# First gate tiles in quarters through the spatial stage, router products and last sums in another order, and a convolution tile inside attention

## The diff under test

In both layers the three gate tiles of f = 0 are cut into pieces of two 128-row steps (six matmuls each, twelve pieces), which are issued between the transposes, the mean, the spatial products and the spread of the roots. The transposes go ahead of the convolution's mean. The branch products come in the order attention, gMLP, convolution, so their weight chunks are regrouped. The convolution's last input tile (`ca` 3) moves from ahead of `uk` to behind attention's second score, its gate into a place of its own (`csig3`). The router's logits are computed with tokens on partitions, without the copy and the turn of `lgT`. The first hidden product of the experts goes ahead of the blocks' token weights on VectorE. In the last expert block the turn of the last hidden tile goes ahead of a `w2` product, the scatter waits for `y` by halves, and the sums of squares of the last norm are taken in four halves, with the table of the square root loaded ahead of them.

```diff
--- before.py
+++ after.py
...
 LAST_STEPS = [_s for _s in STEPS if _s[0] != "gather" and not (_s[0] in ("a", "g") and _s[1] == NB)]
+LAST_STEPS.remove(("turn", NB - 1, 0))
+LAST_STEPS.insert(LAST_STEPS.index(("w2", NB - 2, 1)), ("turn", NB - 1, 0))
 LAST_CHUNKS = [(*_s, _p) for _s in LAST_STEPS for _p in range(parts_of(_s[0]))]
...
         for t in (kv + conv if L else conv + kv) + [("q0", L), ("q1", L), ("q2", L), ("kr", L)] + [
-                (t, L, i) for i in range(1, 4) for t in ("cg", "ca")]:
+                (t, L, i) for i in range(1, 4) for t in ("cg", "ca")][:-1]:
...
 
+                chunks.append(("ca", L, 3))
+                accs.append(("ca", L, 3))
...
             for key, fed in [(("gate", L, f, b), [("gate", L, f, b)]) for b in range(3)] + [
-                    (("brg", L, f), [("br", L, f, 2)]), (("br", L, f), [("br", L, f, 1), ("br", L, f, 0)])]:
+                    (("br", L, f), [("br", L, f, 1), ("br", L, f, 2)]), (("brg", L, f), [("br", L, f, 0)])]:
                 chunks.append(key)
                 accs += fed
...
+        csig3 = place("csig3", [P, TOK], F32, w1 + 34816)
...
+        last_h, last_l = xgh[:, 0:KQ, :], xgl[:, 0:KQ, :]
+
+        def turned(q, steps):
+            return (last_h, last_l) if q == NB - 1 and steps is LAST_STEPS else (hTh, hTl)
...
-            pool.memset(yh[:].bitcast(F32), 0.0)
-            pool.memset(yl[:].bitcast(F32), 0.0).then_inc(y_lo, 1)
+            for half in range(2):
+                cols = slice(512 * half, 512 * half + 512)
+                pool.memset(yh[:, cols].bitcast(F32), 0.0)
+                pool.memset(yl[:, cols].bitcast(F32), 0.0).then_inc(y_lo, 1)
...
-                for i in (2, 3):
-                    column_tile(("cg", L, i), ah, al, KD, nq)
-                    column_tile(("ca", L, i), ah, al, KD, nq)
+                column_tile(("cg", L, 2), ah, al, KD, nq)
+                column_tile(("ca", L, 2), ah, al, KD, nq)
+                column_tile(("cg", L, 3), ah, al, KD, nq)
...
                 for s in range(len(units) + 4):
                     if s < len(units):
                         scores(s)
+                    if s == 1:
+                        column_tile(("ca", L, 3), ah, al, KD, nq)
                     if 2 <= s <= len(units) + 1:
...
-                stat_bank()
-                for k in range(4):
-                    pe.wait_ge(conv_sum, 4 * L + k + 1)
-                    mm = pe.matmul(STAT[:, 0:nq], ones[:], cacc[:, k, 0:nq], start=(k == 0), stop=(k == 3))
-                mm.then_inc(mean_psum, 1)
-
-                for c in range(nq // P):
-                    if c == 0:
-                        pe.wait_ge(vt_ready, 8 * L + 4)
-                    else:
-
-                        pe.wait_ge(vtok_ready, n.next(vtok_ready))
-                    for i in range(4):
-                        mm = pe.transpose(TB[:, i * P:(i + 1) * P], vT[:, i, c * P:(c + 1) * P], ident[:])
-                    mm.then_inc(vt_psum, 1)
-                pe.wait_ge(vtok_ready, n.next(vtok_ready))
-                pe.wait_ge(layer_landed, 16 * 2 * (L + 1))
-                for i in range(4):
+                pieces = [(b_, k) for b_ in range(3) for k in range(0, KD, 2)]
+
+                def gate_pieces(count):
+
+                    for _ in range(count):
+                        b_, k0 = pieces.pop(0)
+                        key = ("gate", L, 0, b_)
+                        wh, wl = weights(key)
+                        b = acc_bank[ACC[key] % 2] if k0 else bank(key)
+                        for k in range(k0, k0 + 2):
+                            cols = slice(k * P, (k + 1) * P)
+                            mm = mm3(b[:, 0:nq], wh[:, cols], wl[:, cols], ah[:, k, 0:nq], al[:, k, 0:nq],
+                                     k == 0, k == KD - 1)
+                        if k0 == KD - 2:
+                            mm.then_inc(chunk_used, 1)
+
+                def spatial(i):
                     if L or i >= 2:
                         pe.wait_ge(sp_done, 4 * L + i - 1)
                     for c in range(nq // P):
@@ -953,20 +973,48 @@
                                            start=True, stop=True, skip_group_check=True)
                     mm.then_inc(sp_psum, 1)
 
+                for c in range(nq // P):
+                    if c == 0:
+                        pe.wait_ge(vt_ready, 8 * L + 4)
+                    else:
+
...
+                    for i in range(4):
+                        mm = pe.transpose(TB[:, i * P:(i + 1) * P], vT[:, i, c * P:(c + 1) * P], ident[:])
+                    mm.then_inc(vt_psum, 1)
+                    gate_pieces(1)
...
+                stat_bank()
+                for k in range(4):
+                    pe.wait_ge(conv_sum, 4 * L + k + 1)
+                    mm = pe.matmul(STAT[:, 0:nq], ones[:], cacc[:, k, 0:nq], start=(k == 0), stop=(k == 3))
+                mm.then_inc(mean_psum, 1)
+                gate_pieces(1)
+                pe.wait_ge(vtok_ready, n.next(vtok_ready))
+                pe.wait_ge(layer_landed, 16 * 2 * (L + 1))
+                spatial(0)
+                spatial(1)
+                gate_pieces(2)
+                spatial(2)
+                gate_pieces(1)
+                spatial(3)
+                gate_pieces(1)
                 stat_bank()
                 sum_squares(4, lambda k: sq4[:, k, 0:nq], nq)
+                gate_pieces(len(pieces) - 1)
+                spread_roots(nq)
+                gate_pieces(1)
+
                 for f in range(8):
                     for b_ in range(3):
-                        column_tile(("gate", L, f, b_), ah, al, KD, nq)
-                        if (f, b_) == (0, 0):
-                            spread_roots(nq)
+                        if f:
+                            column_tile(("gate", L, f, b_), ah, al, KD, nq)
+                    column_tile(("br", L, f), oh, ol, 4, nq, acc=("br", L, f, 1), signal=part)
                     if f == 0:
                         pe.wait_ge(x_lo, xl_seen + 4)
-                    column_tile(("brg", L, f), gmh, gml, 4, nq, acc=("br", L, f, 2))
-                    column_tile(("br", L, f), oh, ol, 4, nq, off=512, acc=("br", L, f, 1), signal=part)
+                    column_tile(("br", L, f), gmh, gml, 4, nq, off=512, acc=("br", L, f, 2))
                     if f == 0:
                         pe.wait_ge(x_lo, xl_seen + 8)
-                    column_tile(("br", L, f), uch, ucl, 4, nq, acc=("br", L, f, 0))
+                    column_tile(("brg", L, f), uch, ucl, 4, nq, acc=("br", L, f, 0))
...
             for k in range(KD):
                 pe.wait_ge(ft_in, k + 1)
-                mm = pe.matmul(MISC[0:8, 0:LAT], rw[:, k, :], fT[:, k, :], start=(k == 0), stop=(k == KD - 1),
-                               skip_group_check=True)
-            mm.then_inc(log_psum, 1)
+                for t in range(2):
+                    mm = pe.matmul(lg_bank[t][:, 0:EXPERTS], fT[:, k, t * P:(t + 1) * P], rw[:, k, :], start=(k == 0),
+                                   stop=(k == KD - 1), skip_group_check=True)
+            mm.then_inc(lg_psum, 1)
...
-                    if (t, half) == (0, 0):
-                        pe.wait_ge(lgt_ready, 1)
-                        for u in range(2):
-                            mm = pe.matmul(MISC[:, LAT + 8 * u:LAT + 8 * u + 8], lgT[:, u * P:(u + 1) * P],
-                                           ident[0:8, 0:8], start=True, stop=True, skip_group_check=True)
-                        mm.then_inc(lg_psum, 1)
...
             def scatter(it, last):
 
-                pe.wait_ge(y_lo, it * 2 + 1)
                 for m in (3,) if last else range(3):
                     half, t = m // 2, m % 2
+                    if m % 2 == 0:
+
+                        pe.wait_ge(y_lo, it * 2 + (half + 1))
...
+                        th, tl = turned(q, steps)
...
-                            mm = mm3((STAT, MISC)[half][:], hTh[:, k, :], hTl[:, k, :], wh[:, cols], wl[:, cols],
+                            mm = mm3((STAT, MISC)[half][:], th[:, k, :], tl[:, k, :], wh[:, cols], wl[:, cols],
...
@@ -1280,8 +1326,9 @@
                     if i >= 2:
 
                         taken(act, ("ca", L, i - 2))
-                    nc.scalar.activation(csig[:, i % 2, 0:nq], b[:, 0:nq], ACT.Sigmoid).then_inc(free, 1)
-                    round_to(CHUNK[("ca", L, i)] + 2)
+                    nc.scalar.activation(gate_place(i)[:, 0:nq], b[:, 0:nq], ACT.Sigmoid).then_inc(free, 1)
+                    if i < 3:
+                        round_to(CHUNK[("ca", L, i)] + 2)
...
+                        if u == 1:
+
+                            taken(act, ("ca", L, 3))
...
-                round_to(CHUNK[("gu", L, 3)] + 2)
+                def gate_of(f, b_):
+                    b, free = await_acc(("gate", L, f, b_))
+                    nc.scalar.activation(gsig[:, b_, 0:nq], b[:, 0:nq], ACT.Sigmoid,
```

(139 more changed lines are left out.)

12 lines of the change are left out of this document (3 added, 9 removed).

## What the kernel has to compute

```python
zl = split_columns(a_lat @ w_in)      # conv, q, kv, k_rope, gmlp, gate
...
def conformer_conv(z, dw, db, ln_g, ln_b, w_proj):
    a, gate = jnp.split(z, 2, axis=-1)
    u = a * jax.nn.sigmoid(gate)
    u = depthwise_conv(u, dw) + db                  # 31 taps
    u = jax.nn.silu(layer_norm(u, ln_g, ln_b))
    return u @ w_proj

def chunk_gmlp(z, ln_g, ln_b, w_s, b_s, w_proj):
    u, v = jnp.split(jax.nn.gelu(z), 2, axis=-1)
    v = layer_norm(v, ln_g, ln_b).reshape(b, n // 128, 128, 8, 64)
    s = jnp.einsum('gpq,bcqgd->bcpgd', w_s, v) + b_s.T[:, :, None]
    return (u * s.reshape(b, n, 512)) @ w_proj

# token mixer: gates = sigmoid(z_gate + b_gate)
y = (g_conv * br_conv + g_attn * br_attn + g_gmlp * br_gmlp) @ w_out
```

## The kernel as it stood

| what | value |
|---|---|
| median of three runs | 2471.49 us |
| the profiled execution | 2458.57 us, span 2456.5 us |
| TensorE matmuls busy | 2349.0 us, 96% of the span |
| VectorE / ScalarE busy | 1701.2 us (69%) / 1355.3 us (55%) |
| chain that ended last, TensorE's share | 87% |
| spatial stage of layer 0, 285 to 300 us | TensorE busy 12.09 of 15 us, granted clock 0.89 |
| spatial stage of layer 1, 1130 to 1150 us | TensorE busy 16.44 of 20 us, granted clock 0.60 |
| router to first expert block, 1318 to 1345 us | TensorE busy 20.65 of 27 us, granted clock 0.89 |
| the end, 2425 to 2456.5 us | TensorE busy 18.39 of 31.5 us, granted clock 0.81 |

### One profiled run, no edit

One profiled execution on the slowest core, in us unless ns is written; L12 is line 12 of the kernel. 1 busy time (PEld: TensorE's weight loads), 2 busy tenths in 40 slices (PEclk: granted clock), 3 DMA queues, 4 the chain that ended last, 5 costly groups with the idle time before them and its releaser, 6 DMA issues.

```text
span 2456.5 us, 33124 instructions
## 1 busy us (share of the span) xinstructions
PE 2349.0 (96%) x12590; PEld 1920.8 (78%) x12590; DVE 1701.2 (69%) x1796; ACT 1355.3 (55%) x1436; POOL 46.1 (2%) x87
## 2 busy tenths in 40 slices
PE   6999899998999998998997999999999999999997
PEld 4867678876788886867995888888888888888886
DVE  4867644426333336796648888898989898989895
ACT  3455442334222234655556777777777777777773
POOL 0010000011000000010000000000000000000000
PEclk9999999999999999998998999999999999999999
DMA  7243123345423233443655999899999999999892
GB/s 283 95 139 131 54 95 111 105 168 216 130 95 101 94 103 124 167 144 107 191 205 224 373 348 365 348 366 352 361 351 360 350 364 353 361 348 365 344 371 103
DMA packets 103251, 569.05 MB, mean 232 GB/s; under 512 B 11760, under 2 KB 13680, under 8 KB 54640
## 3 DMA queue, kind: packets, MB, share of 16 engines
q1 hardware_dynamic: 91632, 525.72, 57.7%
q0 software_dynamic: 11520, 41.95, 4.7%
HBM read 566.58 MB, written 1.05 MB: 231 GB/s over the span
## 4 chain that ended last, share of the span: by engine, by line
PE 87%; DVE 6%; ACT 3%; issue 2%; SPq 1%; DMA 1%; DVEq 0%; ACTq 0%
PE bank L651 26%; PE bank L653 26%; PE bank L652 26%; PE bank L847 1%; PE bank L869 1%; PE bank L1074 1%; PE bank L1140 1%; PE bank L742 1%; ACT whi L1191 1%; DVE hres L1625 1%; DVE wlo L1566 1%; PE bank L856 1%; DVE cacc L1650 1%; DMA mod_s<-in_mod 1%; PE bank L710 1%
## 5 line engine op out<-in xcount | busy, mean ns | idle before, releaser
L1897 DVE TENSOR_TENSOR elo<-eraw,ehi 128x2048 fp32r<-128x2048 f32 x378 | 862.6, 2289 | 131.7 <-ACT ehi L1243 130.7
L1243 ACT CAST ehi<-eraw 128x2048 fp32r<-128x2048 f32 x378 | 723.3, 1917 | 246.1 <-PE bank L653 241.3
L1566 DVE TENSOR_TENSOR wlo<-raw,whi 128x1024 fp32r<-128x1024 f32 x220 | 269.4, 1225 | 283.6 <-ACT whi L1191 282.6
L651 PE MATMUL bank<-ah,whi 128*128 128x512 f32 (+1 forms) x1088 | 394.6, 363 | 9.9 <-DVE wlo L1566 5.8
L651 PE MATMUL bank<-ehi,xgh 128*128 128x512 f32 x1008 | 399.5, 396 | 1.7 <-DVE xgl L1903 1.2
L652 PE MATMUL bank<-elo,xgh 128*128 128x512 f32 x1008 | 393.4, 390 | 0.0
L653 PE MATMUL bank<-ehi,xgl 128*128 128x512 f32 x1008 | 393.1, 390 | 0.0
L652 PE MATMUL bank<-al,whi 128*128 128x512 f32 (+1 forms) x1088 | 390.4, 359 | 0.0
L653 PE MATMUL bank<-ah,wlo 128*128 128x512 f32 (+1 forms) x1088 | 390.0, 358 | 0.0
L1191 ACT CAST whi<-raw 128x1024 fp32r<-128x1024 f32 x220 | 229.3, 1044 | 80.0 <-PE bank L653 79.0
L651 PEld LDWEIGHTS bank<-ah,whi 128*128 128x128 f32 x1088 | 208.6, 192 | 44.5 <-DVE wlo L1566 7.8
(11 more groups left out here) (267 smaller groups left out, 2653.9 us busy)
## 6 DMA issues: line engine op xcount, KB each, us to landing
eraw<-in_moe SPq DMA_DIRECT2D x378, 1024.0 KB, 5.0
raw<-in_dense SPq DMA_DIRECT2D x220, 512.0 KB, 3.3
mod_a<-in_mod POOLq DMA_DIRECT2D x40, 512.0 KB, 3.6
mod_b<-in_mod POOLq DMA_DIRECT2D x40, 512.0 KB, 7.2
mod_s<-in_mod SPq DMA_DIRECT2D x16, 512.0 KB, 13.4
hres<-in_xT SPq DMA_DIRECT2D x1, 2048.0 KB, 8.2
wsT<-in_wsT SPq DMA_DIRECT2D x2, 512.0 KB, 3.4
out_h<-hres SPq DMA_DIRECT2D x2, 512.0 KB, 2.9
```

Source lines behind the costliest of these rows:

```text
L651: pe.matmul(dst, wh, xh, start=first, stop=False, skip_group_check=True)
L1243: nc.scalar.copy(ehi[c % ESPLIT][:], eraw[c % ERAW][:]).then_inc(e_hi, 1)
L1566: dve.tensor_tensor(wlo[c % SPLIT][:], raw[c % RAW][:], whi[c % SPLIT][:].bitcast(F32), ALU.subtract).then_inc(w_lo, 1)
L1897: dve.tensor_tensor(elo[c % ESPLIT][:], eraw[c % ERAW][:], ehi[c % ESPLIT][:].bitcast(F32), ALU.subtract).then_inc(e_lo, 1)
```

## Timing with the edit

The edit saved 0.5% of the run time.

The changed kernel takes 2457.16 us (median of 8 runs, 2449.36 to 2458.86) against 2470.8 us for the kernel before beside it (8 runs): 13.6 us less, a ratio of 0.995 with the 95% interval 0.9928 to 0.9971. The forecast was 28 us less (2443 us; its five terms add up to 29 us).

A forecast was written before the change was run, and what follows sets the result against it. TensorE, busy for 96% of the span, was taken to bound the kernel, so time is won only where it idles; 8 + 7 + 7 + 5 + 2 = 29 us, from 2471.5 to 2443 us, range 2433 to 2456 us.

The forecast's parts named there:

- five terms: Layer 0's spatial stage 8 us, layer 1's 7, router and first hidden product 7, end 5, attention's start 2.
- the way to the other side: Later mean and ScalarE's extra table load delay the convolution product, keys await norms in both layers: near 2478 us; slower 0.03.
- Layer 0's spatial stage: Gate pieces fill the transposes' copies and the roots, attention product fills the bank wait: 8 us with the lower clock.
- the wait at the gate's bank: Layer 0's spatial stage: TensorE waits 2.6 us for a gate's bank; the attention product now stands there.
- the norm has slack: Layer 0's spatial stage: the mean comes later, behind four pieces, so the convolution's norm shifts, but it had slack.
- Layer 1's spatial stage: Gate's bank costs 4.3 us, last taps 2.6 us, at clock 0.60; pieces half as long there: 7 us.
- Router and first expert block: First hidden product, holding TensorE 5.9 us, put ahead of weights and remainders; with the shorter logits 7 us.
- The shorter way of the logits: Router: counted together with the earlier first hidden product, 7 us for both.
- The end: TensorE waits 5.9 us for squares, table and roots; half the squares, table, turn and half of y hidden: 5 us.
- Attention, forecast 2 us: Attention's start waits 5.6 us; moved tile fills part but no longer covers the norms ahead of the keys: 2 us.

## Afterwards

### Why the prediction was wrong in size

The direction was right, and faster was given 0.93. The size was not: 13.6 us came where 28 us were forecast, and 2457.16 us lies just outside the range that ended at 2456 us. The main cause of what was gained is the cutting of the first gate tiles into pieces: with the tiles left whole and all else changed, the kernel took 2460.95 us, a ratio of 0.9989 to the kernel before in place of 0.995, and TensorE stood idle for 6.0 us more in layer 0's spatial stage and 2.9 us more in layer 1's. The main cause of what is missing is that two of the five terms, the router and attention, gave nothing or took something, and that layer 0's stage gave half of its term. In the two traces TensorE's idle time fell by 8.3 us from the first projections to the end, while its busy time grew by 7.6 us at a lower clock. At a mean granted clock of 0.984 and above the change is worth 8.4 us (2449.6 after 2458.0 us), at 0.980 and below 13.2 us (2458.6 after 2471.8 us). What the forecast named as the way to the other side (a later mean, a table load on the way, keys that wait for their norms) came in part, and did not take the gain back.

- **Layer 0's spatial stage, forecast 8 us: 3.4 us in this pair of traces,** 3.4 to 5.9 us in the five executions with the pieces. That the pieces fill the copies held (0.3 us of wait after 2.0 us), and the roots in part (2.1 us after 3.1 us); with whole tiles the stage is as long as before (288.4 against 287.8 us; 284.4 us with the pieces). Mis-sized was the step that counts the wait at the gate's bank as won. A wait as long stands now at the convolution's product, 2.9 us after 2.6 us. Both hang on the same chain of ScalarE and VectorE (mean, squares, spatial products, root, SiLU), and its mean now comes later, starting at 288.56 us instead of 278.70 us. The forecast said that the norm has slack. But the spatial products stand behind the mean, and they start at 293.31 us instead of 287.24 us; this execution was 2 us behind at the start of the stage, so the stage itself holds them up by 4 us. In the chain of the kernel after:

```profile
288.56 3.45 PE bank L989 x8
...
295.94 1.28 ACT L1442
...
306.77 1.28 ACT L1264
...
313.65 1.28 ACT L1463
```

The three lines of 1.28 us are table loads of ScalarE for sigmoid, root and SiLU, all on the chain. The chain before held three as well, for root, SiLU and sigmoid:

```profile
278.70 3.44 PE bank L932 x8
...
299.57 1.28 ACT L1218
...
313.33 1.28 ACT L1413
...
321.18 1.28 ACT L1408
```

The sigmoid's now stands ahead of the root, and ScalarE's copies of the spatial sums wait behind it. The Trainium skill says in "ScalarE: Activation LUTs", section "Rules for kernel authors", to finish all work of one table set before switching to another. The trace agrees: each switch costs 1.28 us on the chain.

- **Layer 1's spatial stage, forecast 7 us: 8.0 us.** The size was right, the reason only in part, so the agreement is in part luck. TensorE's idle time fell by 2.3 of the 8 us (4.2 us of wait remain at the convolution's product), and the rest is clock: it rose from 0.80 to 0.97 over 52 us. The wait for the last taps is also gone where the tile and the larger count of taps behind `gv` are put into the kernel before alone, which took 4.3 us from this stage. With whole tiles 2.8 of the 8 us are lost.

- **Router and first expert block, forecast 7 us: nothing.** This step failed. It took the 5.9 us that TensorE waits for the first hidden product as a matter of order. The wait moved to the first sums of the scatter, 6.4 us, and with the old order put back the kernel took 2450.62 us, a ratio of 0.9942 to the kernel before and so no more than the changed one. VectorE was busy for 26.17 of 27 us there in the profile before, and for 26.62 of 27 us after: it had no time to give, and the new order of its work only moved the wait. TensorE's idle time from the first logits to the second expert block is 8.8 to 9.5 us in all eight kernels that were run, with the old parts or the new; that this stretch took 6.4 us longer in the profile after is clock. The shorter way of the logits gave nothing either: the first maximum starts 7.00 us behind the first logits matmul, after 6.08 us in the profile before, at a granted clock of 0.50 after 0.83. With the logits put back alone the ratio was 0.9939.

- **The end, forecast 5 us: 5.6 us.** This held. The wait for the turned hidden tile (1.5 us) is gone, that for the last rows of `y` fell from 1.4 to 0.5 us and that for the roots from 5.9 to 4.0 us. Together that is 4.3 us, and TensorE's idle time from the last gather on is 8.7 to 8.8 us in all six kernels with the new end and 13.1 us in the two with the old; from the last gather to the end the chain took 163.1 us after 168.6 us.

- **Attention, forecast 2 us: a loss.** The moved tile left the keys to wait for their norms and copies (2.8 us in layer 0; 2.2 and 2.1 us in layer 1) and saves 2.8 us of waits at the scores. The forecast named this cost and set it too low: in the five kernels with the tile moved TensorE's idle time is 5.5 to 5.7 us in layer 0's projections and attention and 18.7 to 19.1 us in layer 1's attention, in the three without 4.3 us and 16.6 to 16.9 us. That is a cost of about 3.5 us in place of a gain of 2 us. Put into the kernel before alone, with the larger count of taps, the tile gave 2468.64 against 2466.51 us, a ratio of 1.0001 (0.9987 to 1.0015).

What stays open is how much of the clock's part of attention's loss belongs to the tile. The traces put layer 1's attention at 149.6 to 153.7 us in the five executions with the tile moved and at 144.2, 144.3 and 150.5 us in the three without, so the clock can fall there with either order. The times at a like clock give the tile a cost of 1 to 5 us.

### What to carry to other kernels

Before a wait is counted as won, look at the engine that ends it: if that engine is busy for the whole stretch, as VectorE was for 26.17 of 27 us, the wait may only move, as here from 5.9 us at one place to 6.4 us at another. Where TensorE waits on a chain of two other engines, filling its gaps with ready work pays only until that chain's end is reached, so what delays the chain (a later mean, a table load moved ahead of its root) has to be taken off the gain: 3.4 to 5.9 us came of 8 us here. A tile that is moved to fill one gap opens another where it stood; here it cost 3.5 us of idle time where 2 us of gain were expected. And where runs differ by their clock, TensorE's idle time by stretch shows what an edit did: it agreed within 1 us between kernels with the same edit, while the lengths of the stretches differed by up to 6 us.

### What the runs showed of the hardware

The granted clock behind the same gaps differed from execution to execution: two kernels with the same instructions up to that point had 0.90 and 0.50 in the same 10 us of attention in layer 1, and did 73 and 45 matmuls in them. Over a whole run the kernel before went from 0.977 to 0.985, and from 2473.6 us (at 0.977) to 2457.5 us (at 0.984) with it. The Trainium skill writes in "TensorE: Matmul & The Clock Gate", Part 1, that "the default state is throttled, and activity releases the throttle", and that the number of matmuls that one kernel runs cold differs from run to run. The traces agree in the second, and in the first so far as they show: the fall to 0.83 came in a stretch where TensorE was busy for 7.34 of 10 us, and there was none where it was busy for 9.54 us. But not each gap brought a fall: with the tile at its old place TensorE was busy for 7.41 of 10 us later in the same stage, at 1.00.

A stretch can look full and be slow: at 0.50 TensorE counts as busy for 10.00 of 10 us with 45 matmuls, where 74 went through in 9.58 us at 1.00. Counting the matmuls beside the busy time shows it at once.
